# Two extra products of identity and ones ahead of the scores of each narrow task in the odd attention

## The chip, the core and the metric

The kernel runs on one core of one Trainium2 chip. The metric is the device time of one execution in microseconds (us). Its engines are TensorE (PE; its weight loads are listed apart as PEld), VectorE (DVE), ScalarE (ACT), GpSimd (POOL) and SyncE (SP), which here only starts transfers. They run side by side and wait for each other through semaphores.

## The reference

A decoder trunk of two layers over 1024 positions and 1024 features, all in f32: an even layer (latent attention and forgetting attention), then an odd layer, each followed by a squared-ReLU MLP and a gated embedding. The change is in the odd layer's attention. Its two head groups, cut to what matters:

```python
for g, (w, d) in enumerate(((128, 1), (512, 4), (2048, 16))):   # dilated: 3 groups x 4 heads
    idx = t[:, None] - d * arange(w // d + 1)                    # keys t, t-d, t-2d, ...
    logits = q[:, g] . k[idx] * scale + group_bias[g]            # -1e30 where idx < 0
    lse = logsumexp(logits); p = exp(logits - lse); out_g = p . v[idx]
o_dil = sum_g softmax_g(lse_g) * out_g
# nsa: 4 heads, one shared key and value head per branch, sigmoid gates
o_cmp = softmax(q . kc * scale, masked) . vc                     # 63 compressed keys
o_sel = softmax(q . k_sel * scale + bias) . v_sel
o_win = softmax(q . k_win * scale + bias, last 512 keys) . v_win
o_nsa = g0 * o_cmp + g1 * o_sel + g2 * o_win
```

## The kernel before

The attention of each layer is cut into tasks: one head and one block of 128 queries. Tasks are ordered by job (a kind and a pair of heads), then head e (0 or 1) of the pair, then block i from 0 to 7, so a head is eight tasks. The odd attention's jobs come as d1, d4, d16 (the dilated groups), cmp (compressed), then the same four for the second pair, and then sel and win for both pairs. The kinds d1, d4, d16 and cmp are narrow: a task has at most 256 keys (d1 and d4: 128 or 256, d16: 128, cmp: 64). They are 2 x 4 x 2 x 8 = 128 tasks, marked `t.small`. All queues are written out by hand from the same list of steps, one task entering at each.

At step s, TensorE's program holds, in this order: a transposition of the values at a job's start (L1159, TR<-IDENT,RV); the scores of task s (`logits`, L1181, ACC<-QK, two products, high and low half of the keys); the value products of the chunk (two tasks) that ended five steps back (`values`, L1211, OP<-PT,VS); the transposes of the probabilities of task s-2 (`turn`, L1195, TR<-IDENT,PBS); and at the end of each half head with e = 1 the transposes of the sums, spread over 128 columns (L1224, TR<-IDENT,SPREAD, four or twice four).

VectorE's program holds at step s: the scores' bias, scale and minimum (L1786, PBS<-ACC,BIAS) of task s, outputs of a half head (L1827 DU, L1831 DM), pieces of the merge of the three dilated groups (L1857 to L1870: DMIN, DM, DL), and the low halves of the turned probabilities of task s-2 (L1797, PT<-TR,PT). ScalarE's holds CORR<-OP (L1419), the high halves (L1445, PT<-TR) and the exponentials (L1451). The merge of a pair starts after its d16 job, while cmp runs.

The scores of narrow tasks go to four half banks of ACC in turn, `score_bank(t)`, so `logits(t)` first waits until VectorE has read the scores of the task four back (`wait(pe, s_ttr, t.acc_free)`), and for a head's first task for the loads of its queries and keys. Turned probabilities go to two banks TR in turn, and `group_free` waits for the reader of the one two groups back. IDENT is the 128x128 identity in f32, ONES 128x128 ones in f32.

Of the kernel before, what the change touches and what calls it, by code (L numbers as in the profile page):

```python
# [21 lines left out]
P = 128  # L22
# [183 lines left out]
def token(kind, block):  # L206

    if kind == "d4":
        return block // 2 + 4 * P * (block % 2)
    return block if kind == "d16" else block * P  # L210
# [182 lines left out]
def wait(eng, sem, value):  # L393
    if value > 0:
        eng.wait_ge(sem, value)
# [3 lines left out]
def program(nc, ins, out):  # L399
# [5 lines left out]
    with ctx:  # L405
        nc_base = 16512 // 32 * 32

        def sb(name, shape, kb, dt=F32):
            return nc.alloc_sbuf_tensor_at(name, shape, dt, offset=nc_base + int(kb * KB))
# [72 lines left out]
        IDENT = sb("IDENT", [P, P], o)  # L482
        ONES = sb("ONES", [P, P], o + 0.5)
# [148 lines left out]
        def prob(t):  # L632
            return PBS[:, t.pb] if t.small else PB[:, t.pb]

        def score_bank(t, c0=0, c1=None):
            c1 = t.w if c1 is None else c1
            if t.small:
                return ACC[:, t.acc // 2, t.acc % 2 * HALF + c0:t.acc % 2 * HALF + c1]
            return ACC[:, t.acc, c0:c1]
# [17 lines left out]
        def group_free(eng, g):  # L657

            if g.seq > 2:
                x = pt_groups[g.seq - 3]  # L660
                if x.what == "sums":
                    eng.wait_ge(s_dl, x.half.dl)
                elif x.half:
                    eng.wait_ge(s_fin, x.half.fin)
                else:
                    eng.wait_ge(s_ptD, x.tr)
# [350 lines left out]
        def _(pe):  # L1017
# [127 lines left out]
            def attention(name):  # L1145
                ph = phases[name]

                def step_of(kind):
                    return {"d4": 4, "d16": 8}.get(kind, 1)

                def turn_v(j):
                    for g, vg in enumerate(j.vgroups):
                        if g == 0:
                            pe.wait_ge(s_load, 16 * j.load)
                        group_free(pe, vg)
                        c = step_of(j.kind)
                        for b in range(4):
                            t0 = token(j.kind, 4 * g + b)
                            tr = nc.tensor.transpose(TR[:, vg.ring, b * P:(b + 1) * P],  # L1159
                                                     RV[:, t0:t0 + c * (P - 1) + 1:c], IDENT[:])  # L1160
                        tr.then_inc(s_tr, 1)

                def logits(t):
                    kind, e, w, c = t.kind, t.e, t.w, step_of(t.kind)
                    wait(pe, s_ttr, t.acc_free)
                    if t.first_of_head and kind == "mla":
                        pe.wait_ge(s_ops, t.job.ops[e])
                    elif t.first_of_head:
                        pe.wait_ge(s_head[e], 16 * t.job.head[e])
                    span = lambda x, b0, m: x[:, token(kind, b0):token(kind, b0) + c * (m - 1) + 1:c]  # L1170
                    q, ql = (span(QK[:, e, m], t.i, P) for m in range(2))
                    if kind == "cmp":
                        kh, kl = KCH[:], KCL[:]
                    else:
                        kh, kl = (span(QK[:, e, 2 + m], t.blocks[0], w) for m in range(2))
                    passes = [(q, kh), (ql, kh), (q, kl)] if kind == "mla" else [(q, kh), (q, kl)]
                    for c0 in range(0, w, HALF):
                        c1 = min(w, c0 + HALF)
                        masked = kind == "fox" and c1 == w
                        for m, (x, k) in enumerate(passes):  # L1180
                            mm = nc.tensor.matmul(score_bank(t, c0, c1), x, k[:, c0:c1], start=m == 0,  # L1181
                                                  stop=m == len(passes) - 1 and not masked)
                        if masked:

                            mm = nc.tensor.matmul(score_bank(t, w - P, w), IDR[:], MKR[:], start=False, stop=True)
                    mm.then_inc(s_qk, 1)

                def turn(t):
                    pe.wait_ge(s_exp, t.no + 1)
                    w = HD if t.kind == "cmp" else P  # L1190
                    for g in t.groups:
                        group_free(pe, g)
                        for y in range(g.n):
                            x = g.first + y
                            tr = nc.tensor.transpose(TR[0:w, g.ring, y * P:(y + 1) * P], prob(t)[:, x * w:(x + 1) * w],  # L1195
                                                     IDENT[:])
                        tr.then_inc(s_tr, 1)

                def values(c):
                    j, col = c.job, c.c % 2 * 256  # L1200
                    pe.wait_ge(s_ptD, c.d)
                    if c.opens:

                        wait(pe, s_o, c.half.no - 1)
                    order = sorted(c.keys, key=lambda x: x[1] - x[2])
                    for n, (k, c0, c1) in enumerate(order):
                        for hl in range(2):
                            v, pt = VS[:, j.slot, k, c.e * P:(c.e + 1) * P], PT[:, c.buf, hl, k - c.k0, c0:c1]
                            if j.kind == "cmp":
                                v, pt = VCS[:, c.e * P:(c.e + 1) * P], PT[0:HD, c.buf, hl, 0, c0:c1]  # L1210
                            mm = nc.tensor.matmul(OP[:, c.half.no % 2, col + c0:col + c1], v, pt,  # L1211
                                                  start=c.opens and n == 0 and hl == 0,
                                                  stop=c.closes and n == len(order) - 1 and hl == 1,
                                                  skip_group_check=True)
                    mm.then_inc(s_pv, 1)

                def turn_spread(h):

                    for m, g in enumerate(h.groups):
                        no = h.spread - len(h.groups) + m + 1  # L1220
                        pe.wait_ge(s_spread, no)
                        group_free(pe, g)
                        for b in range(4):
                            tr = nc.tensor.transpose(TR[:, g.ring, b * P:(b + 1) * P],  # L1224
                                                     SPREAD[no % 2][:, b * P:(b + 1) * P], IDENT[:])
                        tr.then_inc(s_nrm, 1)

                for st in ph.steps:
                    if st.start:
                        turn_v(st.start)  # L1230
                    if st.logits:
                        logits(st.logits)
                    if st.values:
                        values(st.values)
                    if st.turn:
                        turn(st.turn)
                    if st.norm:
                        turn_spread(st.norm)
                pe.wait_ge(s_ttr, ph.end.tasks)
                pe.wait_ge(s_o, ph.end.halves)  # L1240
                pe.wait_ge(s_fin, ph.end.fin)
                pe.wait_ge(s_xl, ph.end.xl)
# [24 lines left out]
            for g in range(3):  # L1267
                t = extras["in0a"][g]
                evacuated([t], 0)
                for h in range(2):  # L1270
# [3 lines left out]
                                          start=True, stop=True)  # L1274
# [21 lines left out]
            t = extras["in1c"][0]  # L1296
# [8 lines left out]
            t = extras["out1"][0]  # L1305
# [4 lines left out]
            for c in range(2):  # L1310
                mm = nc.tensor.matmul(ACC[0:HD, t.pair, HALF:HALF + HD], HIDU[:, 1, c], W2V[:, c],
                                      start=c == 0, stop=c == 1)
# [876 lines left out]
```

## Time and profile before

| | |
|---|---|
| median of 3 runs | 3212.73 us (3208.92 to 3215.19) |
| the profiled execution's own time | 3209.3 us |
| its span, first to last instruction | 3207.5 us |
| TensorE busy, of the span | 2919.3 us, 91% |
| VectorE, ScalarE, GpSimd busy | 41%, 27%, 30% |
| mean granted TensorE clock, of full | 0.958 |

"Busy" is the time covered by an engine's instructions. The ends of matmuls are modelled and neighbours overlap, so a busy TensorE isn't at its peak. The granted clock is in parts of 2.4 GHz: 0.50 is the lower of its two levels, 1.2 GHz. The chain that ended last is followed back from the last instruction, at each step to what released it.

### The profile page before, as it was taken

The numbers are of one execution on the slowest core, as the hardware profiler recorded it, in microseconds if no ns is written. First come the engines' busy times: TensorE is split into PE (matmuls) and PEld (weight loads), VectorE is DVE, ScalarE is ACT, GpSimd is POOL, SyncE is SP. The second block draws the span as 40 slices with busy tenths as digits, with TensorE's granted clock in tenths as the row PEclk, the third lists the DMA queues.
The fourth block names the chain that finished last, engine by engine and source line by source line (L and its number), as shares of the span: only waits on it lengthen the run. The fifth ranks groups of instructions, "written<-read, shape, count | busy, mean of one in ns | idle before, by whom it ended". The sixth has DMA issues, their size and how long they took to land.

```text
span 3207.5 us, 37112 instructions
## 1 busy us (share of the span) xinstructions
PE 2919.3 (91%) x13684; PEld 2384.6 (74%) x13684; DVE 1331.0 (41%) x1905; ACT 860.7 (27%) x1581; POOL 954.0 (30%) x622
## 2 busy tenths in 40 slices
PE   8896888889999999998999966867789999999999
PEld 5785777767888888886788855756658888888867
DVE  4625777416222222227433137687272222222264
ACT  3204676323100001024200035656330100111141
POOL 2330144342333333342233202121423333333342
PEclk9998999999999999999999986779999999999999
DMA  4336432110111111111235164444211111111112
GB/s 153 108 125 184 119 86 67 73 46 30 50 46 48 50 46 46 52 53 53 79 125 213 72 167 110 111 114 120 79 33 47 46 52 46 46 52 46 59 36 76
DMA packets 73791, 253.66 MB, mean 79 GB/s; under 512 B 9699, under 2 KB 13283, under 8 KB 73367
## 3 DMA queue, kind: packets, MB, share of 16 engines
q1 hardware_dynamic: 58728, 196.35, 20.7%
q10 hardware_dynamic: 14944, 55.74, 4.5%
q8 instruction: 73, 1.20, 0.2%
q14 instruction: 46, 0.38, 0.0%
HBM read 203.99 MB, written 52.78 MB: 80 GB/s over the span
## 4 chain that ended last, share of the span: by engine, by line
PE 77%; DVE 14%; issue 4%; ACT 2%; DMA 2%; POOL 1%; SPq 0%; DVEq 0%; ACTq 0%; POOLq 0%
PE ACC L1035 64%; PE OP L1211 3%; PE ACC L1181 3%; PE TR L1195 3%; DVE R L1648 2%; DVE T L1671 1%; DVE H L1674 1%; DVE PT L1797 1%; PE OP L1105 1%; DVE XL L1654 1%; ACT PT L1445 1%; PE TR L1224 1%; DVE PB L1786 1%; DVE XF L1843 1%; PE TR L1159 1%
## 5 line engine op out<-in xcount | busy, mean ns | idle before, releaser
L873 POOL CAST WH<-RAW 128x1024 fp32r<-128x1024 f32 x203 | 216.4, 1066 | 1561.1 <-PE ACC L1035 1541.4
L1035 PE MATMUL ACC<-XH,WH 128*128 128x512 f32 x1792 | 575.6, 403 | 72.2 <-DVE XL L1654 38.3
L1035 PE MATMUL ACC<-XL,WH 128*128 128x512 f32 x1792 | 556.1, 392 | 0.0
L1035 PE MATMUL ACC<-XH,WL 128*128 128x512 f32 x1792 | 555.4, 391 | 0.0
L875 POOL TENSOR_TENSOR WL<-RAW,WH 128x1024 fp32r<-128x1024 f32 x203 | 495.7, 2442 | 24.8 <-POOL WH L873 1.5
L1035 PEld LDWEIGHTS ACC<-XH,WH 128*128 128x128 f32 x1792 | 337.8, 190 | 173.0 <-issue 90.1
L1035 PEld LDWEIGHTS ACC<-XL,WH 128*128 128x128 f32 x1792 | 338.9, 189 | 71.8
L1035 PEld LDWEIGHTS ACC<-XH,WL 128*128 128x128 f32 x1792 | 338.7, 189 | 71.7
L1407 ACT ACTIVATE HH<-T 128x1024 fp32r<-128x1024 f32 x64 | 67.9, 1062 | 1155.7 <-DVE T L1696 1155.7
L1703 DVE TENSOR_TENSOR M<-M,ACC 128x1024 f32<-128x1024 f32 x128 | 156.3, 1221 | 481.8 <-PE ACC L1035 479.6
L1035 PE MATMUL ACC<-HH,WH 128*128 128x512 f32 x1024 | 316.6, 390 | 3.3 <-DVE M L1703 3.1
L1035 PE MATMUL ACC<-HL,WH 128*128 128x512 f32 x1024 | 315.4, 389 | 0.0
L1035 PE MATMUL ACC<-HH,WL 128*128 128x512 f32 x1024 | 315.2, 389 | 0.0
L1181 PE MATMUL ACC<-QK 128*128 128x512 f32 (+3 forms) x864 | 236.5, 387 | 12.2 <-DMA QK<-y_odds 5.5
L1696 DVE SCALAR_TENSOR_TENSOR T<-ACC,R 128x1024 f32<-128x1024 f32 x64 | 78.3, 1224 | 405.8 <-PE ACC L1035 405.8
L1797 DVE TENSOR_TENSOR PT<-TR,PT 128x512 fp32r<-128x512 f32 (+4 forms) x416 | 191.2, 476 | 112.2 <-ACT PT L1445 107.6
L1035 PEld LDWEIGHTS ACC<-HH,WH 128*128 128x128 f32 x1024 | 191.0, 188 | 48.2 <-issue 9.5
L1035 PEld LDWEIGHTS ACC<-HL,WH 128*128 128x128 f32 x1024 | 192.2, 188 | 40.1
L1035 PEld LDWEIGHTS ACC<-HH,WL 128*128 128x128 f32 x1024 | 192.2, 188 | 40.1
L1445 ACT ACTIVATE PT<-TR 128x512 fp32r<-128x512 f32 (+4 forms) x416 | 168.8, 427 | 176.4 <-PE TR L1195 172.0
L1195 PE MATMUL TR<-IDENT,PB 128*128 128x128 f32 x840 | 136.7, 285 | 54.2 <-DVE PT L1797 21.7
L1181 PEld LDWEIGHTS ACC<-QK 128*128 128x128 f32 x864 | 165.4, 224 | 24.5 <-issue 6.1
(192 smaller groups left out, 3467.4 us busy)
## 6 DMA issues: line engine op xcount, KB each, us to landing
RAW<-in_w SPq DMA_DIRECT2D x203, 512.0 KB, 3.4
QK<-y_odds SPq DMA_DIRECT2D x128, 256.0 KB, 5.2
y_odds<-HALVES ACTq DMA_DIRECT2D x16, 1024.0 KB, 5.1
QK<-y_foxs SPq DMA_DIRECT2D x48, 256.0 KB, 5.5
y_foxs<-HALVES ACTq DMA_DIRECT2D x8, 1024.0 KB, 5.3
y_kv<-Q ACTq DMA_DIRECT2D x8, 512.0 KB, 2.6
BIAS<-y_f SPq DMA_DIRECT2D x8, 512.0 KB, 7.5
H<-in_xT ACTq DMA_DIRECT2D x8, 512.0 KB, 7.5
```

What stands on the lines that cost most here:

```text
L873: nc.gpsimd.tensor_copy(WH[:, slot], RAW[:, slot]).then_inc(s_whi, 1)
L875: nc.gpsimd.tensor_tensor(WL[:, slot], RAW[:, slot], WH[:, slot].bitcast(F32), ALU.subtract).then_inc(s_split, 1)
L1035: mm = nc.tensor.matmul(acc[:, h * HALF:(h + 1) * HALF], w(k), x[:, k, h * HALF:(h + 1) * HALF], start=first and k == k0 and w is ws and x ...
L1181: mm = nc.tensor.matmul(score_bank(t, c0, c1), x, k[:, c0:c1], start=m == 0, stop=m == len(passes) - 1 and not masked)
L1195: tr = nc.tensor.transpose(TR[0:w, g.ring, y * P:(y + 1) * P], prob(t)[:, x * w:(x + 1) * w], IDENT[:])
L1211: mm = nc.tensor.matmul(OP[:, c.half.no % 2, col + c0:col + c1], v, pt, start=c.opens and n == 0 and hl == 0, stop=c.closes and n == len(o ...
L1407: nc.scalar.activation(HH[:, t.idx], x, ACT.Square).then_inc(s_hhi, 1)
L1445: nc.scalar.activation(PT[0:r, c.buf, 0, k0:k0 + g.n, m * P:(m + 1) * P], src.rearrange("p (k q) -> p k q", q=P), ACT.Copy).then_inc(s_ptA, 1)
L1648: V_.reciprocal(r[:], r[:]).then_inc(s_R, 1)
L1696: V_.scalar_tensor_tensor(out=x, in0=ACC[:, t.pair], scalar=0.0, in1=R[:], op0=ALU.max, op1=ALU.mult).then_inc(s_evD, 1)
L1703: V_.tensor_tensor(M[:, t.idx], M[:, t.idx], ACC[:, t.pair], ALU.add).then_inc(s_evD, 1)
L1797: V_.tensor_tensor(lo, TR[0:r, g.ring, 0:g.n * P].rearrange("p (k q) -> p k q", q=P), hi.bitcast(F32), ALU.subtract).then_inc(s_ptD, 1)
```

## The change

In `logits(t)`, after the waits and ahead of the scores, each narrow task gets two products of the identity (stationary) and the ones (moving), 128 columns, written to the task's own score bank. The scores that follow start their accumulation anew and overwrite them; of cmp's bank, which holds 64 columns of scores, the other 64 are read by nobody.

```diff
@@ -1167,6 +1167,9 @@
                         pe.wait_ge(s_ops, t.job.ops[e])
                     elif t.first_of_head:
                         pe.wait_ge(s_head[e], 16 * t.job.head[e])
+                    if t.small:
+                        for _ in range(2):
+                            nc.tensor.matmul(score_bank(t, 0, P), IDENT[:], ONES[:], start=True, stop=True)
                     span = lambda x, b0, m: x[:, token(kind, b0):token(kind, b0) + c * (m - 1) + 1:c]
                     q, ql = (span(QK[:, e, m], t.i, P) for m in range(2))
                     if kind == "cmp":
```

On TensorE, from the transposition of the values of pair 0's d4 job on, the program of before has these rows (the left number is the line, then the tiles, the columns and the count):

```order
L1159 MATMUL TR<-IDENT,RV 128x128 x8
L1181 MATMUL ACC<-QK 128x128 x2
L1211 MATMUL OP<-PT,VS 128x256 x2
L1211 MATMUL OP<-PT,VS 128x128 x4
L1195 MATMUL TR<-IDENT,PBS 128x128 x2
L1224 MATMUL TR<-IDENT,SPREAD_82 128x128 x4
L1224 MATMUL TR<-IDENT,SPREAD_81 128x128 x4
L1181 MATMUL ACC<-QK 128x256 x2
L1195 MATMUL TR<-IDENT,PBS 128x128 x2
L1181 MATMUL ACC<-QK 128x128 x2
L1211 MATMUL OP<-PT,VS 128x256 x2
```

In the changed program the same place reads, with line numbers three higher from the scores on:

```order
L1159 MATMUL TR<-IDENT,RV 128x128 x8
L1172 MATMUL ACC<-ONES,IDENT 128x128 x2
L1184 MATMUL ACC<-QK 128x128 x2
L1214 MATMUL OP<-PT,VS 128x256 x2
L1214 MATMUL OP<-PT,VS 128x128 x4
L1198 MATMUL TR<-IDENT,PBS 128x128 x2
L1227 MATMUL TR<-IDENT,SPREAD_82 128x128 x4
L1227 MATMUL TR<-IDENT,SPREAD_81 128x128 x4
L1172 MATMUL ACC<-ONES,IDENT 128x128 x2
L1184 MATMUL ACC<-QK 128x256 x2
L1198 MATMUL TR<-IDENT,PBS 128x128 x2
```

Nothing has changed its place against anything else; each pair of scores now has a row of two products just ahead of it, also where it stands right behind the spread transposes. The other engines' programs and the even attention's tasks are the same as before.

## Rows read from the trace of the kernel before

**Rows 1.** The page: busy shares, and the granted clock in 40 slices.
```profile
PE 2919.3 (91%) x13684; PEld 2384.6 (74%) x13684; DVE 1331.0 (41%) x1905; ACT 860.7 (27%) x1581; POOL 954.0 (30%) x622
...
PEclk9998999999999999999999986779999999999999
```
**Rows 2.** Windows: narrow stage, first head, pair 1's d4, d16 (e=1), cmp; columns named.
```profile
core 0: us, PE busy (x) PEld busy (x) DVE busy (x) ACT busy (x) POOL busy (x), PEclk, DMA share, GB/s
1893.50:2112.00 218.50, 157.18 (x825) 137.14 (x826) 164.12 (x477) 133.49 (x443) 50.50 (x40) 0.71 0.54 127
1894.50:1901.80 7.30, 6.71 (x34) 6.07 (x34) 5.21 (x22) 5.90 (x21) 0.00 (x0) 0.60 0.99 239
...
2026.70:2039.30 12.60, 10.47 (x66) 9.25 (x65) 8.27 (x30) 8.64 (x28) 1.23 (x2) 1.00 0.54 132
2039.30:2049.90 10.60, 9.07 (x54) 7.89 (x52) 8.13 (x29) 8.43 (x30) 1.17 (x2) 1.00 0.91 203
...
2062.40:2071.60 9.20, 8.52 (x42) 8.20 (x42) 5.66 (x27) 6.55 (x28) 1.17 (x2) 0.50 0.25 60
2071.60:2087.70 16.10, 13.03 (x59) 11.28 (x58) 10.33 (x33) 8.68 (x31) 1.23 (x2) 0.50 0.33 81
2087.70:2111.80 24.10, 10.03 (x38) 7.55 (x38) 22.79 (x42) 10.17 (x30) 14.93 (x6) 0.50 0.63 151
```
**Rows 3.** Chain that ended last, 1893.5 to 2112 us: by line, and its load.
```profile
by line: issue 17.5%; PE ACC L1181 8.2%; PE TR L1224 7.0%; PE TR L1195 6.7%; DVE DU L1827 6.7%; PE OP L1211 6.4%; DVE PT L1797 5.4%; DVE DM L1831 5.2%; DMA QK<-y_odds 5.1%; DVE DL L1863 4.8%; DVE PBS L1786 4.2%; ACT CORR L1419 3.3%; ACT PBS
...
1890.12 11.10 DMA QK<-y_odds
```
**Rows 4.** The chain in pair 1's d4, e=0: start us, us, what.
```profile
2028.40 0.58 PE ACC L1181 x2
...
2031.03 0.30 PE TR L1195
...
2038.45 0.45 PE ACC L1181 x2
```
**Rows 5.** Waits from 1893.5 to 2112 us: total us, times, longest.
```profile
PE TR L1195 <- DVE PT L1797: 33.4, 28, 4.2
...
DVE PBS L1786 <- PE ACC L1181: 22.0, 15, 4.3
```
**Rows 6.** TensorE's plain f32 products: the group's mean, and runs in the timeline.
```profile
L1051 PE MATMUL OP<-CBF,W 128*128 128x64 f32 x64 | 7.4, 276 | 0.0
...
1815.76 3.96 PE L1051 MATMUL OP<-CBF,W 128*128 128x64 f32 x34
...
705.79 1.88 PE L1118 MATMUL OP<-T,ONES 128*128 128x512 f32 x4
```
**Rows 7.** Chain pieces alike at full clock (2050, 2055) and half (2066, 2072).
```profile
2050.15 1.06 PE TR L1224 x8
...
2055.67 0.44 PE OP L1211 x4
...
2066.82 0.85 PE OP L1211 x4
...
2072.54 1.87 PE TR L1224 x8
```
**Rows 8.** Timeline of TensorE, rows with an idle time: d1, d4, d16, e=1.
```profile
2018.71 0.41 PE L1195 MATMUL TR<-IDENT,PBS 128*128 128x128 f32 x2 [0.72 <-DVE PT L1797]
...
2042.31 0.41 PE L1195 MATMUL TR<-IDENT,PBS 128*128 128x128 f32 x2 [0.52 <-DVE PT L1797]
...
2066.02 0.45 PE L1195 MATMUL TR<-IDENT,PBS 128*128 128x128 f32 x1 [0.34 <-DVE PT L1797]
```
**Rows 9.** Windows ahead of a fall and ahead of a rise of the clock.
```profile
2057.30:2060.70 3.40, 1.98 (x13) 1.70 (x11) 2.46 (x4) 2.01 (x5) 0.00 (x0) 1.00 0.00 0
...
2009.50:2012.90 3.40, 3.40 (x16) 3.17 (x17) 2.10 (x7) 2.60 (x9) 3.26 (x3) 0.50 0.00 0
```
**Rows 10.** Chain by line: pair 1's d16, e=1; then its cmp, e=0.
```profile
by line: issue 21.6%; PE OP L1211 21.5%; PE TR L1195 15.1%; ACT CORR L1419 13.1%; ACT PBS L1451 9.7%; DVE DU L1827 7.3%; PE ACC L1181 7.3%; DVE PT L1797 6.3%; ACT PT L1445 0.6%; ACTq L395 0.2%
...
by line: PE TR L1224 23.1%; DVE DM L1831 13.5%; DVE DU L1827 12.4%; PE OP L1211 11.3%; issue 10.2%; PE TR L1195 9.2%; DVE DMIN L1857 7.1%; PE ACC L1181 6.8%; DVE PBS L1786 5.5%; DVE PT L1797 1.6%; DVE DMIN L1854 0.8%; DVE NML L1786 0.2%
```

## The prediction

> **What bounds the kernel now.** The page comes first: TensorE is busy 91% of the span and no other engine over 41%, but the slices of busy tenths (80.2 us each) show one place where this isn't so: the 25th to 27th (1925 to 2165 us) hold a granted clock of 6 and 7 tenths where nearly all others hold 9 [rows 1]. Then the windows by head of the odd attention's narrow tasks. They run from 1893.5 to 2112.0 us, 218.5 us for 128 tasks, 1.71 us each; over them TensorE's records cover 157.18 us, VectorE's 164.12, ScalarE's 133.49, and the granted clock averages 0.71 [rows 2]. No engine is full: the stage is a chain that goes round TensorE, VectorE and ScalarE. The reader should see three kinds of head. At full clock (d4, e = 0 and 1) TensorE's records cover 10.47 of 12.60 us and 9.07 of 10.60. At half clock (0.50) d16's second head has 8.52 of 9.20, and the first compressed head 13.03 of 16.10. In the second compressed head VectorE does the merge and is busy 22.79 of 24.10 us, with TensorE at 10.03 [rows 2]. All of it repeats for pair 0 and pair 1.
>
> Third, the chain that ended last, over the same stage: scores (PE ACC L1181) hold 8.2% of it, 17.9 us, transposes 7.0 and 6.7% and value products 6.4% [rows 3]. A piece of scores on it is 0.41 to 0.58 us (two products of one task), 0.45 in the middle, so about 40 of the 128 tasks have their scores on the chain. In one head, pair 1's d4 e = 0, six of eight do: a transpose stands behind them on the same engine, or VectorE is waiting for them; the first and the last of the six stand in the rows [rows 4]. Last, the waits: VectorE waits for scores 22.0 us in 15 waits, while transposes on TensorE wait 33.4 us in 28 for VectorE's PT [rows 5]. So there is idle time on TensorE, but most of it stands before a transpose, behind the scores in program order.
>
> **The change, part by part.** It adds 2 products to each of 128 narrow tasks, 256 in all, and removes nothing. It adds no wait: they stand behind the wait for a free score bank and for the head's load, ahead of the scores. Behind them on TensorE are the task's own scores, the value products and the transposes two tasks back; VectorE waits for the first, ScalarE for the last.
>
> The price of one. Both operands are plain f32. Such a product is two records in this trace: 32 products of the compress loop into OP are 64 records, the eight of T and Q with ONES below are four records per 512-column pair [rows 6]. At full clock the rows give, for one record, start to start: (3.96 - 0.28)/33 = 0.112 us with 64 columns, and (1.88 - 0.59)/3 = 0.43 us with 512 columns, 0.107 per 128. So 0.11 us a record, 0.22 a product, and 0.45 us a task. At half clock eight 128-column transposes take 1.87 us where they take 1.06 at full [rows 7]; (1.87 - 0.43)/7 = 0.21 us a record, and 0.83 us a task. Whole program: 128 x 0.45 = 57 us of new work on TensorE at full clock.
>
> *On the chain.* 40 tasks x 0.45 = 18 us. There is nothing else between such a task's scores and what waits for them, so their whole price shows.
>
> *Tasks whose scores are beside the chain.* The cover is TensorE's idle time. In d4's second head TensorE has one idle time, 0.52 us (the row's bracket), in each four tasks [rows 8]. Four tasks bring 4 x 0.45 = 1.8 us, so 1.3 us can't be covered; two such fours in each of two heads give 5.1 us, less the 0.9 already counted on the chain, so about 4. In d1's second head the like idle is 0.72 us (2018.71), so 1.1 us a four, 4.3 us less 0.9, some 3 more. These idles are measured to modelled ends, and the sequencer has a little more room than they say; I take 6 for both. d16's second head at half clock has 0.34 us idle in 4.6 us [rows 8]; at full clock it would have more than a microsecond, and I take nothing beyond its chain share. In the merging heads the second compressed head gives TensorE 14 us free out of 24.10 [rows 2], so the products there cost nothing; if VectorE's merge were gone they would cost 8 x 0.45 = 3.6 us a head.
>
> *The first head.* Its eight tasks run in 7.3 us at a clock of 0.60 with 6.71 us of TensorE records [rows 2], beside a load that lands at 1901.22 and releases the second head [rows 3]. At half clock the products need 8 x 0.83 = 6.6 us, at full 3.6; with 0.6 us idle ahead of that load's landing and the clock likely to rise sooner, I take 3 us late behind the load.
>
> *What the clock gives back.* Twice (1948 to 2013 and 2061 to 2126) the clock is at half, 1.2 of 2.4 GHz. It fell after a stretch in which TensorE's records covered 1.98 of 3.40 us, and rose after one in which they covered 3.40 of 3.40 [rows 9]. More work on TensorE speaks for the higher level in d16's second head and, less surely, in the first compressed head; not where the merge holds it idle for over half the time. On the chain in d16's second head value products hold 21.5% and transposes 15.1% of 9.2 us, in the compressed head spread transposes 23.1%, value products 11.3% and transposes 9.2% of 16.1 us [rows 10]. By the same pieces at both levels (0.85 and 0.44 us for four value products, 1.87 and 1.06 for eight transposes, 0.45 and 0.30 for one) [rows 4, 7] that is 3.8 x 0.49 + 3.7 x 0.43 + 2.9 x 0.33 = 4.4 us a pair, 8.8 for both, as an upper bound, since VectorE and ScalarE are close behind. I take half, 4 us.
>
> The Trainium skill (TensorE: Matmul & The Clock Gate, "What's actually happening") says that the array's default state is the throttled one and that activity releases it. The rows about the two levels agree with it. Taken alone it would give the 8.8 us back and nothing on the other side, and filler work would be a gain; that is the first rival below.
>
> **Sum.** 18 + 6 + 3 - 4 = 23 us on the profiled execution's own 3209.3 us, which gives 3232. The median of the runs shown is 3212.7, 3.4 us above that execution, so 3236 as a median; I say 3235, 0.7% slower. The rest of the program is not touched, and starts later by as much: it waits for the end of this stage.
>
> **The rivals.**
> *Faster: the clock pays for it (chance 0.12).* The half-clock stretches vanish, those of the merging heads as well, and the products sit in idle time. For it: 61 us of the 218.5 are idle on TensorE by its records [rows 2], and the clock rose after a filled one [rows 9]. Against it: six of eight scores on the chain in a head that already has full clock, which nothing can speed up [rows 4]. Gains 8.8 plus some 2 us a pair in the first d1 head of pair 1 and the first wide tasks, 13 in all; it wins if fewer than 13/0.45 = 29 tasks pay. With 5 paying: 3202.
> *No change (0.10).* The same, with some 25 to 35 tasks paying: 3207 to 3219.
> *Everything pays (0.08).* The three engines wait for each other in a ring, 33.4 us of it before transposes that stand behind the scores [rows 5], and a delay of the scores moves what those transposes wait for as well. 128 x 0.45 = 57 us, and 0.83 instead of 0.45 where the clock stays at half: up to 70. 3265 to 3283.
> *Clock not moved (within my forecast).* The cold heads stay at half: no 4 us back, and about 12 chain tasks at 0.83: 23 + 4 + 12 x 0.38 = 32 us, 3244.
> *The change does nothing:* its products would have to be dropped; they are in TensorE's program, so no chance is kept.
>
> **How the numbers follow.** My forecast, slower by 8 to 45 us (3221 to 3258), has 0.70; its own range is 3221 to 3258. With 0.12 below 3206 and 0.08 above 3263, a range of 3212 to 3258 leaves out some 0.2. A measurement of this kernel tells about 0.2%, 6.4 us, from no change: faster 0.12, within it 0.11, slower 0.77.
>
> **What would show it.** In the profile after: 512 records of the new products, about 0.11 us start to start at full clock; d4's first heads longer by about 2.7 us (6 x 0.45), d4's second heads by 2 or more with TensorE's one idle per four tasks gone; the second compressed heads unchanged at 24.1 us; d16's second head at full clock and at or a little above 9.2 us. The time is wrong if d4's heads stay within a microsecond of 12.6 and 10.6 (the products are covered after all), if the compressed heads shrink by more than 2 us (the clock was worth more), or if d16's second head grows by 3 (everything pays).

## The result, and the profile after

The changed kernel takes 3225.5 us (median of 6 runs, 3223.5 to 3230.0) against 3211.2 for the kernel before (6 runs, 3206.9 to 3216.0): ratio 1.0051, 95% interval 1.004 to 1.0062, slower. The forecast was slower, 3235, range 3212 to 3258: the sign and the range hold. The step is 14 us between the medians, 16 by the ratio, where the forecast's sum was 23.

The page after, the two lines that answer to [rows 1]:

```profile
PE 2949.2 (92%) x14196; PEld 2420.7 (75%) x14196; DVE 1335.9 (41%) x1905; ACT 862.7 (27%) x1581; POOL 954.4 (30%) x622
...
PEclk9998999999999999999999988979999999999999
```

TensorE has 512 records more (14196 - 13684), and the dip in the granted clock is shallower. The windows of the changed kernel, columns as in [rows 2]: the narrow stage, pair 1's d4 (two heads), d16's second head, the two compressed heads, and the wide tasks (sel and win) behind:

```profile
1894.70:2130.80 236.10, 190.89 (x1331) 177.83 (x1331) 168.50 (x475) 135.56 (x442) 50.66 (x40) 0.90 0.48 115
...
2038.20:2053.60 15.40, 13.64 (x98) 12.86 (x98) 8.52 (x29) 8.68 (x28) 1.23 (x2) 1.00 0.47 111
2053.60:2066.40 12.80, 12.31 (x90) 11.99 (x88) 8.61 (x29) 8.63 (x29) 1.17 (x2) 1.00 0.71 166
...
2081.70:2091.30 9.60, 9.60 (x74) 9.60 (x73) 6.43 (x26) 6.64 (x26) 1.17 (x2) 1.00 0.22 57
2091.30:2106.80 15.50, 11.63 (x95) 10.39 (x94) 10.62 (x34) 8.65 (x31) 1.23 (x2) 1.00 0.35 90
2106.80:2130.80 24.00, 12.55 (x62) 10.38 (x62) 22.69 (x42) 10.17 (x30) 14.94 (x6) 0.61 0.60 141
2130.80:2277.90 147.10, 112.58 (x773) 98.03 (x773) 115.90 (x284) 97.79 (x239) 22.04 (x21) 0.95 0.42 102
```

Read against [rows 2]: the clock is full in d16's second head (0.50 before) and in the first compressed head (0.50 before), and averages 0.90 instead of 0.71. VectorE's and ScalarE's busy times grow by 4 and 2 us, TensorE's by 34 us, and its records now cover d16's second head entirely. From VectorE's step on the first scores of the stage to its step on the first scores behind it, the stage goes from 217.2 to 236.1 us, 18.8 longer (all numbers of a stage below are measured so).

Heads are measured here from VectorE's step on the first scores of one to that of the next (us, and mean granted clock):

| head | before | after | one product | d16 only | ahead of the transposes: two | one |
|---|---|---|---|---|---|---|
| d1 e=0, pair 0 | 7.26 (0.60) | 8.45 (0.86) | 7.21 | 7.03 | 8.68 | 7.41 |
| d1 e=1, pair 1 | 10.74 (1.00) | 11.93 (1.00) | 11.16 | 11.10 | 11.99 | 11.20 |
| d4 e=0, pair 1 | 12.56 (1.00) | 15.43 (1.00) | 13.95 | 13.30 | 14.40 | 13.49 |
| d4 e=1, pair 1 | 10.67 (1.00) | 12.76 (1.00) | 11.12 | 10.67 | 12.98 | 11.20 |
| d16 e=0, pair 1 | 12.49 (0.93) | 15.33 (1.00) | 13.74 | 15.33 | 14.10 | 14.12 (0.88) |
| d16 e=1, pair 1 | 9.22 (0.50) | 9.60 (1.00) | 10.26 (0.67) | 9.53 (1.00) | 10.06 (1.00) | 8.70 (1.00) |
| cmp e=0, pair 1 | 16.11 (0.50) | 15.42 (1.00) | 14.26 (0.86) | 14.82 (0.63) | 14.74 (1.00) | 13.97 (1.00) |
| cmp e=1, pair 1 | 24.03 (0.50) | 24.04 (0.61) | 24.03 | 24.04 | 24.04 | 24.03 |
| all narrow heads | 217.2 | 236.1 | 221.7 | 222.4 | 230.3 | 218.5 |
| wide tasks | 152.0 | 147.1 | 151.2 | 151.1 | 153.2 | 151.1 |

The columns "one product", "d16 only" and the last two are the experiments e3, e8, e9 and e10 below. Each column is one profiled execution. A head can differ by about a microsecond with where the clock falls: in e5 below, the kernel before once more, pair 1's first d16 head took 13.57 us at 0.65 where the table has 12.49 at 0.93. The second d16 head, at 0.50 in both, took 9.22 both times.

The chain that ended last, over the narrow stage of the changed kernel by line, and pieces of it in pair 1's d4, e=0, which answer to [rows 3] and [rows 4] (start us, us, what):

```profile
by line: PE ACC L1172 17.8%; PE ACC L1184 14.8%; issue 12.1%; PE OP L1214 7.8%; PE TR L1198 7.3%; DVE DM L1834 4.8%; DVE PT L1800 4.5%; DVE DL L1866 4.4%; PE TR L1227 4.1%; DVE DU L1830 3.6%; DVE PBS L1789 3.3%; DVE DM L1863 2.5%; DVE DL L1
...
2043.46 0.30 PE TR L1198
2043.76 0.45 PE ACC L1172 x4
2044.20 0.57 PE ACC L1184 x2
2044.78 0.22 PE TR L1198 x2
2045.00 0.45 PE ACC L1172 x4
2045.44 0.45 PE ACC L1184 x2
```

Two products are four records and 0.45 us, as priced. The line of the products holds 17.8% of the window's 237.5 us, 42 us. Counted piece by piece it is the products of 88 tasks of 128 (80 pieces of 0.45 us, and a few of 0.85 to 1.19 at half clock), and not the 40 of the forecast; yet the stage grew by 18.8 us. So a chain's share after a change doesn't say what the change cost: where TensorE becomes the longest way round, its pieces take the place of others that were nearly as long. VectorE's DU goes from 6.7% in [rows 3] to 3.6%, its DM L1831 (now L1834) from 5.2 to 4.8%, "issue" from 17.5 to 12.1%.

### The profile page after: what moved, and what is told of

Its sections match the earlier page's. It is cut to its first block, busy times and chain, and to the rows that moved or that the text cites. A ratio compares the mean times of both kernels' runs of the same rounds, so it can differ in the third digit from the quotient of the medians.

```text
span 3221.7 us, 38136 instructions
## 1 busy us (share of the span) xinstructions
PE 2949.2 (92%) x14196; PEld 2420.7 (75%) x14196; DVE 1335.9 (41%) x1905; ACT 862.7 (27%) x1581; POOL 954.4 (30%) x622
## 4 chain that ended last, share of the span: by engine, by line
PE 78%; DVE 13%; issue 4%; ACT 2%; DMA 2%; POOL 1%; SPq 0%; DVEq 0%; ACTq 0%; POOLq 0%
PE ACC L1035 64%; PE ACC L1184 4%; PE OP L1214 3%; PE TR L1198 3%; DVE R L1651 2%; DVE T L1674 1%; DVE H L1677 1%; PE OP L1105 1%; DVE PT L1800 1%; PE ACC L1172 1%; DVE XL L1657 1%; ACT PT L1448 1%; DVE PB L1789 1%; PE TR L1227 1%; DVE XF L1846 1%
```

## The experiments

Ratios are to the kernel before, run beside on the same chip, with 95% intervals; its medians there were 3209.5 to 3211.8 us. The edits of e1, e2, e3, e7, e8 and e11 are to the changed kernel; those of e4, e9, e10 and e12 are to the kernel before.

### One part of the change: d4 alone, and the cold heads alone

```diff
-                        for _ in range(2):
+                        for _ in range(2 if kind == "d4" else 0):
```


> The two products stay in the 32 tasks of the d4 heads alone (full clock already before), and are gone from the 96 others. In the changed kernel's profile the d4 heads took 2.87 us (e=0) and 2.09 us (e=1) more than before, in both pairs. Theory (the price is paid where the scores stand on the ring of the three engines): the same heads pay the same again, 2 x (2.87 + 2.09) = 9.9 us, all others nothing, time about 3221, ratio 1.003. First rival (each product costs the same wherever it stands): a quarter of the narrow stage's 18.8 us, 4.7 us, ratio 1.0015. Second rival (all is paid): 32 x 0.45 = 14.4 us, ratio 1.0045.

3223.5 us, ratio 1.004 (1.0024 to 1.0055). The narrow stage took 228.5 us, 11.2 more; pair 1's d4 heads took 15.43 and 12.76, exactly what they take in the changed kernel, and d1's and d16's of that pair what they took before; pair 0's first d4 head took 16.33 at a clock of 0.97, 0.9 more than there, which is most of the rest of the 11.2. The first rival misses: 32 tasks, a quarter of all, bring more than half of the 18.8 us. The time alone doesn't tell the theory from the second rival, whose 1.0045 lies in the interval (the median is 13.6 us above the kernel before, the profiled execution was the shortest of five); the d4 heads do: they paid what the theory said, about 9.9 us over those of before where the clock is alike, and not the 14.4 that all of their products take.

```diff
-                        for _ in range(2):
+                        for _ in range(2 if kind == "cmp" or (kind == "d16" and e == 1) else 0):
```


> The two products stay only in d16's second heads and in the compressed heads, 48 tasks, the ones that ran at half clock before. Theory (products there sit in idle time, and the clock they keep up pays the rest): d16's second heads +0.4 us each, first compressed heads -0.7, second compressed heads 0; with what the clock does to the heads behind, -3 to +1 us in all, ratio 0.999 to 1.0003. Rival (each product costs the same wherever it stands): 48/128 of 18.8 us, +7 us, ratio 1.0022. A second rival: without products in d16's first heads the clock has already fallen, d16's second heads pay at half clock, up to 0.8 us a task in 16 tasks less what is covered: +5 us or more.

3218.4 us, ratio 1.0029 (1.0018 to 1.0039): the theory fell. The time and the stage (223.0 us, 5.8 more) leave both rivals open; the heads decide for the second, since the compressed heads pay nothing. The windows of pair 1's d16 heads:

```profile
2050.40:2064.30 13.90, 10.68 (x58) 9.90 (x58) 8.64 (x29) 8.68 (x28) 1.17 (x2) 0.79 0.33 73
2064.30:2075.50 11.20, 11.20 (x74) 11.20 (x73) 6.40 (x26) 6.51 (x26) 1.17 (x2) 0.81 0.19 48
```

Without products in the first head the clock falls there (0.79), the second head begins at half clock with its products, and takes 11.2 us where it takes 9.2 without any (at half clock) and 9.6 with them at full clock. That is 4.0 us for the two second heads, a little less than the rival's 5; the first d16 heads, which have no products here, took 13.9 us each, 2.0 more in all, and d4's heads 1.2 more in all. The first compressed heads gained 0.65 us each, as forecast; the second stayed at 24.0.

### The amount: one, and four

```diff
-                        for _ in range(2):
+                        for _ in range(1):
```


> One product instead of two in each of the 128 narrow tasks: half of the added work. Theory (idle time covers the first part, the ring pays the rest): the d4 first heads, with six of eight scores on the chain, pay half, 1.4 us; the d4 second heads pay less than half, 0.4 to 0.8 us instead of 2.09, since they had some idle time; the clock still stays up in d16. In all 6 to 8 us in the narrow stage. Rival (proportional): each head pays half of what it paid with two, 9.4 us. Second rival: one product isn't enough to hold the clock up in d16's second and the first compressed heads; they stay at 0.50, and pay on top of it: over 10 us.

3211.7 us, ratio 1.0006 (0.9996 to 1.0017): not to be told from before. The narrow stage took 221.7 us, +4.5, less than the theory's 6 to 8. The d4 heads pay 1.39 and 0.45 us where two products cost 2.87 and 2.09: the first head pays in proportion, the second has its idle time as cover. The clock stays up in d16's first heads (1.00) but not in its second ones, which run at 0.67 and pay 1.0; so the second rival is right in part for them, and wrong for the first compressed heads, which gained 1.8 at 0.86.

```diff
-                        for _ in range(2):
+                        for _ in range(4):
```


> Four products instead of two in each narrow task. Theory (idle time on TensorE is used up by the first two, the ring pays each further one): with two, a d4 first head paid 2.87 us; the next two cost 8 x 0.45 = 3.6 at most and 6 x 0.45 = 2.7 at least, so 18.1 to 19.1 us for the head; a d4 second head 12.76 + 3.6 = 16.3; the compressed second heads, busy with VectorE's merge, still 24.0. The narrow stage is 236 + 12 x (2.7 to 3.6), 268 to 280 us, time about 3260. Rival (one half of the price stays hidden whatever the number): twice of 18.8, narrow stage 255, time 3245.

3271.8 us, ratio 1.0195 (1.018 to 1.0211); narrow stage 276.2 us, in the theory's 268 to 280 and far from the rival's 255; the time is above the theory's 3260. Pair 1's d4 heads took 18.44 and 16.00. So of 57 us of new work on TensorE, the first two products a task show 19, and of another 57 the next two show 40. In the d1, d4 and d16 heads the second two products of each task cost 3.0 to 3.6 us a head, of their 3.6, but for 0.8 in pair 1's first d1 head; in the compressed heads they cost 1.8, 1.8, 0.8 and nothing.

### Only the clock's side

```diff
-                        for _ in range(2):
+                        for _ in range(2 if kind == "d16" else 0):
```


> The two products stay in both d16 heads alone (32 tasks). Question: what is the full clock worth to the compressed head behind, which has no products here. In the changed kernel d16's heads took 15.33 and 9.60 us, all at full clock, against 12.5 to 13.3 and 9.2. Theory (products in d16 hold the clock up and pay 2.8 + 0.4 us a pair; the compressed head starts at full clock and gains where its pieces on TensorE shorten): compressed first head 14.3 to 15.4 against 16.1, if the clock stays up in it; in all 2 x (2.8 + 0.4 - 1) = +4 us, ratio 1.0014. Rival (without its own products the compressed head falls to half clock at once): it takes 16.1 again, and the sum is +6.4 us, ratio 1.002.

3211.8 us, ratio 1.0004 (0.9995 to 1.0013), less than either ratio that was expected; narrow stage 222.4, +5.1, between the two sums. Pair 1's d16 second head and the compressed head behind it, which has no products here:

```profile
2068.50:2078.10 9.60, 9.60 (x73) 9.55 (x72) 6.43 (x27) 6.66 (x26) 1.18 (x2) 1.00 0.22 57
2078.10:2092.90 14.80, 10.80 (x56) 9.10 (x54) 10.32 (x34) 8.65 (x31) 1.23 (x2) 0.62 0.40 96
```

The compressed head starts at full clock, falls within it (0.62) and is still 1.3 us shorter than at half clock.

### The place: ahead of the transposes

```diff
                     if st.values:
                         values(st.values)
+                    nxt = following.get(st.logits.no) if st.logits else None
+                    if nxt and nxt.small:
+                        wait(pe, s_ttr, nxt.acc_free)
+                        fill(nxt)
                     if st.turn:
                         turn(st.turn)
```
Here `nxt` is the next task and `fill` the two products into its score bank; their definitions are left out. The pair of the first narrow task stays ahead of its scores.

> The same 256 products, each pair one place earlier in TensorE's program: behind the value products and ahead of the transposes of the step before, instead of right ahead of the scores (the first task's pair stays). TensorE's idle times stand before the transposes, so a pair there can fill one even where the task has no other. Theory (place decides: a product costs nothing where the engine then waits anyway): d4's first heads, where two of eight transposes wait for the merge's DM, pay about 2 instead of 2.87 us, its second heads 1 instead of 2.09; the narrow stage 226 to 232 us instead of 236, the clock as in the changed kernel; time 3218 to 3225. Rival (only the amount counts): each head as in the changed kernel to within 0.3 us, narrow stage 236. Second rival: the delay of the transposes goes on to ScalarE and VectorE, which were waiting for them (41.4 us in 49 waits before), and the stage is longer, 240 or more.

3225.3 us, ratio 1.0044 (1.003 to 1.0058), so in time not to be told from the change, and just above the 3218 to 3225 expected; the profile tells them apart. Narrow stage 230.3 us, 5.8 less than the same products ahead of the scores. The d4 first head pays 1.84 instead of 2.87, as the theory said; the second pays 2.3 where it said 1, so there the theory fell and the rival that only the amount counts is right (12.98 against 12.76 in the changed kernel): that head has hardly any idle time left to place anything in, TensorE's records cover 12.51 of 13.00 us.

The same place with one product a task:

> One product in each narrow task, at the same earlier place. With one product ahead of the scores the narrow stage took 221.7 us (217.2 without). Theory: at the earlier place the first product costs next to nothing in the heads at full clock (d4 12.6 to 13.3 and 10.7 to 10.9 against 13.9 and 11.1), while d16's second heads, at a clock between the levels, still pay 0.5 to 1 and the first compressed heads gain 1 to 1.8 us: narrow stage 216 to 220, the same time as before to within 0.1%. Rival (only the amount counts): 221.7 to within 0.5.

3210.8 us, ratio 1.0009 (0.9996 to 1.0022); narrow stage 218.5 us in the profile, 1.3 more than before. The two heads that were cold, pair 1:

```profile
2064.90:2073.60 8.70, 8.70 (x61) 8.47 (x61) 5.70 (x28) 6.46 (x28) 1.18 (x2) 1.00 0.26 63
2073.60:2087.60 14.00, 10.23 (x75) 8.40 (x74) 10.37 (x34) 8.57 (x31) 1.23 (x2) 1.00 0.45 110
```

8.7 and 14.0 us against 9.2 and 16.1 in [rows 2]: full clock, net of one product a task, is worth 2.7 us in this pair. In pair 0 the clock fell within the compressed head (15.16 us at 0.79), and it is worth 1.4. The heads at full clock pay it back: in pair 1, 0.5 in d1's second, 0.9 in d4's first (1.4 with the product ahead of the scores) and 0.5 in d4's second (0.4), and 1.6 in d16's first, at 0.88. So the sum is in the theory's 216 to 220, but by other entries than it had: d16's second heads were to pay 0.5 to 1 and gained 0.5, and d4's heads (13.49 and 11.20) are above what it gave them. The place helps in d4's first heads, not in its second ones.

### Filling the merge, and the one that gains

```diff
-                        for _ in range(2):
+                        for _ in range(4 if kind == "cmp" and e == 1 and t.i >= 3 else 0):
```


> No products but in the second compressed heads, four in each task from block 3 on: 10 tasks, where VectorE's merge leaves TensorE idle for 1 to 4 us a task. Question: is the clock that they keep up worth anything to the heads behind, d1's first of pair 1 (16.8 us at 0.59) and sel's first (21.9 at 0.68). Theory (at full clock d1's first head would save the longer transposes and value products on its chain, about 1.5 us, sel's first the same): 24.0 us for the compressed heads themselves, 15.3 and 20.5 behind them, time 3 us less, ratio 0.999. Rival (VectorE's last merge steps, two reciprocals of 3.3 us each, set those heads' time whatever the clock): within 0.5 us of before, ratio 1.000.

3208.2 us, ratio 0.9995 (0.9986 to 1.0004). The window of pair 1's second compressed head:

```profile
2085.60:2109.60 24.00, 16.77 (x78) 14.81 (x78) 22.69 (x41) 10.19 (x30) 14.97 (x6) 0.57 0.59 137
```

Forty products, twenty in each of the two heads, cost nothing there, but they didn't hold the clock either (0.57), and d1's first head of pair 1, behind them, took 16.77 us at 0.59, as before. So what full clock would be worth behind the merge stays open.

The same place as in e10, in fewer tasks (definitions left out again):

```diff
+                    nxt = following.get(st.logits.no) if st.logits else None
+                    if nxt and (nxt.kind == "d16" or nxt.kind == "cmp" and nxt.e == 0):
+                        wait(pe, s_ttr, nxt.acc_free)
+                        fill(nxt)
```


> One product a task, ahead of the transposes, and only in both d16 heads and the first compressed heads (48 tasks), where the clock had fallen; none in d1, d4 and the second compressed heads. From the heads measured with one product at this place at full clock: d16's first heads 13.2 (12.5 to 13.3 before), second heads 8.7 (9.2), first compressed heads 14.0 (16.1). Theory (at one product, in idle time, the clock is worth more than the product costs): 2 us less a pair, narrow stage 213 to 215 us instead of 217.2 to 218.4, time 3205 to 3207, ratio 0.9985 to 0.9995. Rival (without the products in d4 ahead of it the clock dips at d16's start, as it did before, and d16's heads pay at half clock): narrow stage 217 to 219, ratio 1.000.

3206.9 us against 3211.8, ratio 0.9985 (0.9976 to 0.9994): faster than the kernel before, by 5 us where its own executions spread over 13. The gain rests on these times alone. The profiled execution was the longest of the eleven (3216.9 us), and its narrow stage took 220.0 us, 2.8 more than before and more than the theory (213 to 215) or the rival (217 to 219) allowed. It shows both at work: pair 0's d16 second head, then pair 1's.

```profile
1951.40:1963.60 12.20, 12.20 (x58) 12.20 (x58) 5.82 (x27) 6.42 (x28) 1.17 (x2) 0.50 0.14 44
...
2068.20:2076.90 8.70, 8.70 (x61) 8.48 (x61) 5.71 (x28) 6.48 (x28) 1.17 (x2) 1.00 0.22 63
```

With the same instructions, the head takes 8.7 us when the clock stays up and 12.2 when it has fallen, where it takes 9.2 at half clock without products. The two d16 heads and the first compressed head together are 3.8 us longer than before in pair 0, and 0.9 shorter in pair 1. TensorE's records (their ends are modelled) cover all of the 12.20 us, and the clock still stayed low: the rise after such a stretch in [rows 9] isn't a rule that one could count on.

### Where the wide tasks' 5 us came from

A pure delay of 86 such products ahead of the compress loop, none in the tasks:

```diff
+                for _ in range(86):
+                    nc.tensor.matmul(OP[:, 0, 0:P], IDENT[:], ONES[:], start=True, stop=True)
                 for which, acc in ((0, OP), (1, TR)):
```


> No products in the narrow tasks; 86 of the same products stand in one row ahead of the compress loop, in a stage where TensorE has no idle time, some 80 us before the odd attention: 86 x 0.22 = 19 us of pure delay, as much as the narrow tasks' end came later in the changed kernel (19.0 us). Question: in the changed kernel the wide tasks (sel and win) behind them took 5 us less than before, with nothing changed in them. Theory (the granted clock there depends on when in the chip's own time the pauses fall): with the same delay and nothing else, the wide tasks' time changes too, by 2 us or more, the narrow heads' time by less than 2 in all; time before + 14 to + 19. Rival (what the products did to the clock at the end of the narrow stage carries over): the wide tasks take what they took before, 152 us to within 0.5, and the time is before + 19.

3229.8 us, ratio 1.0066 (1.0051 to 1.0081), and both kernels unchanged, profiled once more:

> The kernel before, unchanged, profiled once more, so that the granted clock's pauses fall at another moment of the program. The profiles so far put the wide tasks (sel and win) at 147.1 to 154.2 us with nothing changed in them. Theory (the moment at which the chip's clock is decided, against the program, differs from execution to execution and moves these tasks by itself): the narrow stage stays at 217 to 219 us, the wide tasks come out anywhere from 147 to 154. Rival (the wide tasks' time belongs to the kernel): 152.0 within 0.5 again.

> The changed kernel, unchanged, profiled once more. Theory: the narrow stage is again at 236 us (its clock is full nearly throughout, so there is little left to move), the wide tasks at some other value between 147 and 154. Rival (the products at the end of the narrow stage speed the wide tasks): 147.1 within 0.5 again.

The wide tasks' windows: before; e5, the same kernel again; e6, the changed kernel again (its first profile has 147.10 us at 0.95, in the windows at the start); e4, the delay.

```profile
2111.80:2263.80 152.00, 117.61 (x773) 102.92 (x773) 115.89 (x284) 97.88 (x239) 22.05 (x21) 0.90 0.40 98
```
```profile
2111.60:2262.70 151.10, 117.43 (x773) 102.63 (x772) 115.89 (x283) 97.70 (x239) 22.02 (x21) 0.90 0.41 99
```
```profile
2129.20:2282.80 153.60, 119.56 (x773) 105.08 (x772) 116.05 (x283) 97.79 (x239) 22.03 (x21) 0.88 0.40 98
```
```profile
2130.90:2280.20 149.30, 114.43 (x773) 99.70 (x773) 116.13 (x284) 97.71 (x239) 22.04 (x21) 0.93 0.41 100
```

One and the same changed kernel has 147.1 us at a mean clock of 0.95 and 153.6 at 0.88, with VectorE's and ScalarE's work alike to 0.2 us. So the 5 us belong to the execution, not to the kernel. The delay of e4 moved the wide tasks to 149.3 us and the narrow stage to 218.6, as its theory had it, though the time rose by 19.9 us, just above the 14 to 19 that were expected. The narrow stage is steadier: 217.2 and 218.4 us before, 236.1 and 235.8 after (from first to last head), so that the change costs 17.4 to 18.9 us there, and these two pairs of executions differ by 14.2 and 19.7 us. From the stage to the median there is as much play: the medians of e1, e2, e3 and e8 moved by 13.6, 8.5, 1.8 and 2.2 us, their profiled narrow stages by 11.2, 5.8, 4.5 and 5.1.

## Why the prediction was right, step by step, and where its sizes were off

*The price of a product* (0.11 us a record, 0.45 a task, 512 records): right, 0.45 us and 512.

*On the chain, 18 us for 40 tasks; six of eight in a d4 first head:* the head was forecast at +2.7 and paid 2.87, and e1 shows the same 2.87 when nothing else has products. In d16's first heads the chain of before has the scores of five tasks each, 2.2 us at 0.45, and they paid 2.0 and 2.8. So where it can be told by head, the count held as a price; it isn't the number of tasks that the chain passes through afterwards (88). The 18 us of the whole stage can't be told from the other terms in any one profile.

*Beside the chain, 6 us more:* mis-sized in one place. d4's second heads were to pay 2.6 each with their chain share, and paid 2.09; d1's second heads were to pay 2.2 each and paid 0.45 and 1.19, 2.7 us less for both. The step took one bracket of idle time as all the room there was. By the windows TensorE had 1.5 us of the head free in d4 (records over 9.07 of 10.60), and 2.5 and 2.4 in d1's two (9.03 of 11.50, 8.39 of 10.80); afterwards its records cover 12.31 of 12.80 and 11.4 of 11.9. An estimate from these, 8 x 0.45 = 3.6 less the whole idle time, gives 2.1 and 1.1 to 1.2: what d4's second heads and pair 1's d1 head paid. Pair 0's d1 head paid 0.7 less than it gives, and the runs don't show why; nor does the estimate fit one product a task, which still cost 0.45 and 0.42.

*The first head, 3 us:* 1.2 us (8.45 against 7.26). The clock rose sooner, 0.86 instead of 0.60, as was thought likely, but that was in part luck: in e5, the kernel before once more, it rose as soon without any products (0.81, 7.04 us). Against that execution the head paid 1.4, so the size was too high either way.

*The clock gives back 4 us:* the level did rise in both kinds of head that were named, and not in the second compressed heads. The change there is +0.4 us for a d16 second head and -0.7 for a first compressed head, -0.6 for both pairs in all. The reason given, a filled stretch ahead of a rise in [rows 9], is weaker than it looked (e12). The forecast for these four heads was 12 chain tasks x 0.45 = 5.4 less 4, so +1.4: too high by 2.0. The halving of the 8.8 us was a choice without a row behind it, and it took too little: e10 has 2.7 us in pair 1 net of one product a task, against the 2 a pair taken before any price. The Trainium skill (TensorE: Matmul & The Clock Gate, "What's actually happening") says that activity releases the throttle; the windows agree in d16's second heads (0.50 before, 1.00 with the products). That filler is a gain by this alone isn't so at two products a task, 18.8 us more.

*The second compressed heads, nothing:* 24.04 against 24.03 us.

*The sum:* 23 us forecast for the narrow stage, 18.8 measured in the first pair of profiles; too much were d1's second heads (2.7, of which the rounding of 7 to 6 took 1 back), the first head (1.8) and the cold heads (2.0), too little pair 1's first d1 head (1.84 measured, 0.9 as two chain tasks); every other entry is off by less than 1 us. So the total is nearer than its parts: errors of both signs met. *"The rest starts later by as much"* holds only to the few microseconds by which the clock moves the wide tasks in each execution; in the profile of the change it hid 5 of the 18.8.

*The rivals:* "The clock pays for it" failed: with the clock's gain already inside, the stage grew by 18.8 us, and the d4 heads alone, at full clock before, paid 9.9. In a smaller form it may be right: one product, at another place, only where the clock had fallen (e12), by the times alone. "No change" failed by the time, 3225.5 against its 3219. "Clock not moved" failed by the windows, 1.00 where they had 0.50. "Everything pays" failed at two products, 18.8 us of 57, and is nearer for the next two, 40 of 57.

## What to carry to other kernels

In this kernel filler products were free only where the engine had idle time to spare (forty in the merging heads, e11). Where its program is already the longest way round the ring of engines, nearly every record is paid, and each portion costs more than the one before (4.5 us for one a task, 18.8 for two, 59 for four). So count head by head what it delays, and take the engine's whole idle time there, not one gap. Ahead of an instruction that waits anyway it cost less in d4's first heads (1.84 for 2.87) and no less in its second ones. A clock that is kept up by filler pays only as long as it stays up: begun at half clock, one product a task made d16's second head 12.2 us; without any, at half clock, it takes 9.2, and with the product at full clock 8.7.

## What the runs showed of the hardware

The same kernel's tasks took 147.1 and 153.6 us in two executions, at a mean granted clock of 0.95 and 0.88, by where the half-clock stretches fell; so a difference of a few microseconds between single profiles of two variants of this kernel doesn't tell them apart, unless it stands in the same head at the same clock. And a head of eight tasks ran in two ways with the same instructions: 8.7 us at 1.00 and 12.2 us at 0.50, TensorE's records covering all of it in both, and in neither did the level change within the head.
